# A hybrid transformer block with a mixture of experts: the two transposes of an expert's activation, and the weight splits around them, move one unit

## The chip, the cores and the metric

The kernel runs on one core of a Trainium2 chip. Its time is device microseconds from start to end of one execution. The core has five engines that run their own instruction streams in order: TensorE (PE in the profile), VectorE (DVE), ScalarE (ACT), GpSimd (POOL) and SyncE (SP). They meet through semaphores. All loads of weights are issued by SyncE and carried by the core's 16 DMA engines.

## The reference

One layer on 512 tokens of width 1024, in float32: RMS norm, one input projection, three token mixers side by side (differential attention, mLSTM, cross-attention into 256 memory tokens), gated and summed with a residual. Behind it comes a mixture of experts, and the change touches this last part alone:

```python
logits = xt @ router_w + router_b
top_v, top_i = lax.top_k(logits, 4)                  # 4 of 32 experts for each token
top_w = softmax(top_v)
xs = xt[tok]                                         # the tokens, sorted by expert
h = ragged_dot(xs, w_gate_up, group_sizes) + b_gate_up[e]      # 1024 -> 2 x 1024
gate, up = h[:, :1024], h[:, 1024:]
gate = minimum(gate, 7.0);  up = clip(up, -7.0, 7.0)
a = (up + 1.0) * (gate * sigmoid(1.702 * gate))
y = ragged_dot(a, w_down, group_sizes) + b_down[e]             # 1024 -> 1024
out = segment_sum(y * top_w, tok)
```

## The kernel before

The experts are seated in an order found at run time: those with many tokens are "big" (up to 128 tokens), those with few are "small" (up to 64). Expert 0 and the last are big and have code of their own (`end` for the last); between them a loop runs over 15 pairs, a small expert n = 1, 3, ..., 29 and then a big one n = 2, 4, ..., 30. Fourteen pairs are rounds of the loop, the fifteenth is written out behind it.

An expert's weights are 12 units of 1 MB (128 x 2048 floats), with one buffer `moe_raw` each: positions 0 to 3 are up, 4 to 7 down, 8 to 11 gate. SyncE reloads a position as soon as its last use is counted on the semaphore `s_use`.

A big expert multiplies in float32 by splitting. For each unit ScalarE copies the raw weights into a rounded `moe_hi` (`big_hi`, line 2235, one of six buffers), VectorE subtracts it to get `moe_lo` (`big_lo`, line 2240), and TensorE then does hi x hi, lo x hi and hi x lo products, 12 matmuls (`unit`, lines 2292 to 2294). The offset `off` of `big_hi` and `big_lo` counts units in their order of use: 0 to 3 up, 4 to 7 gate, 8 to 11 down. A small expert needs no split: `small_unit` (line 2306) multiplies the raw unit with 64 tokens.

The stages of neighbouring experts are interleaved. While expert n is on TensorE with its up and gate products, expert n - 1 has its down product between them:

- small n: bias and four small up units; among them the two halves of the previous (big) activation are turned (`turn_a`, line 2389, four 128 x 128 transposes each); four split down units of n - 1; four small gate units, with the gathered tokens of n + 1 turned (`turn_x`) after the second.
- big n: bias and four split up units; among them the one turn of the previous (small) activation; four small down units of n - 1 (`small_unit` on `moe_aTs`); bias and four split gate units with `turn_x` after the second.

`turn_a` needs the activation `moe_a` that VectorE makes in `swiglu` (line 2443) from ScalarE's `silu` (`moe_sg`, line 2426) and VectorE's `clip` (`moe_um`, line 2433). The turned activation sits in PSUM until ScalarE has kept it: `keep_a_small` (line 2462, tile `moe_aTs`) for a small expert, `keep_a_hi` with VectorE's `keep_a_lo` for a big one. ScalarE also scales each down product (`weigh`, `weigh_small`, tile `moe_y`) and keeps the turned tokens (`keep_x_hi`, `keep_x_small`). GpSimd gathers the tokens and adds the results into the output by indirect DMA. No scheduler sets the order: on each engine it is that of the functions `small` and `big` as written, and every engine stops at an instruction whose semaphore isn't there yet, with all that stands behind it.

Of the kernel before, what the change touches and what calls it, by code (L numbers as in the profile page):

```python
# [2178 lines left out]
def stage_moe(K, ctx):  # L2179
# [37 lines left out]
    def nth(b, off):  # L2217

        return b * 12 + off
# [22 lines left out]
    def before(n, off):  # L2242

        if off < 2:
            return count(n - 2, 10 + off)
        if off < 6:
            return count(n - 1, 4 + off - 2)
        if off < 10:
            return count(n, off - 6)
        return count(n, off - 2)  # L2250

    def place(off):

        return (0, 1, 2, 3, 8, 9, 10, 11, 4, 5, 6, 7)[off]

    def big_hi(act, n, off):

        pos = place(off)
        free = None if isinstance(n, int) and n == 0 and off < 6 else before(n, off)
        hi(act, off % 6, pos, n * 16 + 16, free)  # L2260

    def big_lo(dve, b, off):

        lo(dve, nth(b, off), off % 6, place(off))
# [118 lines left out]
    def turn_a(pe, n, h, step=1):  # L2383

        pe.wait_ge(s_a, START + n * 2 + (h + step))
        if not (isinstance(n, int) and n == 0):
            pe.wait_ge(s_aTl, START + n * 2 + (h - 1))
        for k in range(4):
            mm = nc.tensor.transpose(Tb[h][:, k * P:(k + 1) * P], a[:, (4 * h + k) * P:(4 * h + k + 1) * P],  # L2389
                                     K.ident[:])  # L2390
        mm.then_inc(s_aT, step)

    def down_ready(pe, n, h):

        pe.wait_ge(s_aTl, START + n * 2 + (h + 1))
# [138 lines left out]
    with nc.Block(no_gpsimd_drain=True) as block:  # L2534
# [30 lines left out]
        @block.tensor  # L2565
        def _(pe):
            def big_part(n, b, first, banks, par):
                for p in range(4):
                    unit(pe, nth(b, first + p), (first + p) % 6, place(first + p), banks, XTh[par], XTl[par], 2 * p,
                         False, p == 3)  # L2570
                    yield p

            def small_part(n, first, bank):
                for p in range(4):
                    small_unit(pe, first + p, n * 16 + 16, bank, xs_up, 2 * p, False, p == 3)
                    yield p

            def small(n, it):
                up_ready(pe, n)
                small_bias(1, UP[0], 0)  # L2580
                for p in small_part(n, 0, UP[0]):
                    if p in (1, 2):
                        turn_a(pe, n - 1, p - 1)
                for p in range(4):
                    if p % 2 == 0:
                        down_ready(pe, n - 1, p // 2)
                    unit(pe, nth(it, 8 + p), (8 + p) % 6, 4 + p, Yb, aTh, aTl, 2 * p, p == 0, p == 3)
                gate_ready(pe, n)
                small_bias(1, GATE[0], 2)
                for p in small_part(n, 8, GATE[0]):  # L2590
                    if p == 1:
                        turn_x(pe, n + 1)

            def big(n, b, last):
                up_ready(pe, n)
                bias(0, UP, 0)
                for p in big_part(n, b, 0, UP, 0):
                    if p == 2:
                        turn_a(pe, n - 1, 0, 2)
                down_ready(pe, n - 1, 1)  # L2600
                for p in range(4):
                    small_unit(pe, 4 + p, n * 16, Yb[0], xs_down, 2 * p, p == 0, p == 3)
                gate_ready(pe, n)
                bias(0, GATE, 2)
                for p in big_part(n, b, 4, GATE, 0):
                    if p == 1:
                        turn_x(pe, n + 1)

            def end():
                n = NE - 1  # L2610
                place_ = lambda i: (END0 + i, (END0 + i) % 6, END[i][1])
                up_ready(pe, n)
                bias(1, UP, 0)
                for p in range(4):
                    unit(pe, *place_(p), UP, XTh[1], XTl[1], 2 * p, False, p == 3)
                    if p == 1:
                        turn_a(pe, n - 1, 0)
                        turn_a(pe, n - 1, 1)
                for p in range(4):
                    if p % 2 == 0:  # L2620
                        down_ready(pe, n - 1, p // 2)
                    unit(pe, *place_(4 + p), Yb, aTh, aTl, 2 * p, p == 0, p == 3)
                gate_ready(pe, n)
                bias(1, GATE, 2)
                for p in range(4):
                    unit(pe, *place_(8 + p), GATE, XTh[1], XTl[1], 2 * p, False, p == 3)
                turn_a(pe, n, 0)
                pe.wait_ge(s_ys, n * 2)
                for p in range(4):
                    if p == 1:  # L2630
                        turn_a(pe, n, 1)
                    if p % 2 == 0:
                        down_ready(pe, n, p // 2)
                    unit(pe, *place_(12 + p), Yb, aTh, aTl, 2 * p, p == 0, p == 3)

            turn_x(pe, 0)
            first_unit(pe)
            for t in range(TT):
                bias_down(pe, t)
                if t < TT - 1:  # L2640
                    unit(pe, t + 1, t + 1, t + 1, UP, XTh[0], XTl[0], 2 * (t + 1), False, t == 2, 5 if t == 2 else 1)
            turn_x(pe, 1)
            bias(0, GATE, 2)
            for p in big_part(0, 0, 4, GATE, 0):
                pass
            pairs(pe, small, big)
            end()

            def item(i, n):
                base = SPLITS + i * 12  # L2650
                turn_x(pe, n)
                up_ready(pe, n)
                bias(0, UP, 0)
                for p in range(4):
                    unit(pe, base + p, p, p, UP, XTh[0], XTl[0], 2 * p, False, p == 3)
                gate_ready(pe, n)
                bias(0, GATE, 2)
                for p in range(4):
                    unit(pe, base + (4 + p), (4 + p) % 6, 8 + p, GATE, XTh[0], XTl[0], 2 * p, False, p == 3)
                for h in range(2):  # L2660
                    turn_a(pe, n, h)
                down_ready(pe, n, 1)
                for p in range(4):
                    unit(pe, base + (8 + p), (8 + p) % 6, 4 + p, Yb, aTh, aTl, 2 * p, p == 0, p == 3)
            overflow(pe, item)

        @block.scalar
        def _(act):
            def small(n, it):
                for h in range(2):  # L2670
                    silu(act, n - 1, h)
                big_hi(act, n - 1, 8)
                for h in range(2):
                    keep_a_hi(act, n - 1, h)
                for off in (9, 10, 11):
                    big_hi(act, n - 1, off)
                weigh(act, n - 1)
                keep_x_hi(act, n + 1, 0)
                big_hi(act, n + 1, 0)

            def big(n, b, last):
                silu(act, n - 1, 0, 2)
                for off in (1, 2, 3):
                    big_hi(act, n, off)
                keep_a_small(act, n - 1)
                for off in (4, 5):
                    big_hi(act, n, off)
                weigh_small(act, n - 1)
                big_hi(act, n, 6)
                if last:  # L2690
                    keep_x_hi(act, n + 1, 1)
                else:
                    keep_x_small(act, n + 1)
                big_hi(act, n, 7)
# [121 lines left out]
        def _(dve):  # L2816
            def small(n, it):
                for h in range(2):
                    swiglu(dve, n - 1, h)
                big_lo(dve, it, 8)  # L2820
                for h in range(2):
                    keep_a_lo(dve, it, h)
                clip(dve, n, 0, 2)
                for off in (9, 10, 11):
                    big_lo(dve, it, off)
                keep_x_lo(dve, it + 1, 0)
                big_lo(dve, it + 1, 0)

            def big(n, b, last):
                swiglu(dve, n - 1, 0, 2)  # L2830
                for off in (1, 2, 3, 4, 5):
                    big_lo(dve, b, off)
                for h in range(2):
                    clip(dve, n, h)
                big_lo(dve, b, 6)
                if last:
                    keep_x_lo(dve, b + 1, 1)
                big_lo(dve, b, 7)
# [249 lines left out]
```

## Time and profile before

| | |
|---|---|
| median of three runs | 2187.43 us (2186.81 to 2189.25) |
| the profiled execution | 2187.43 us, its span 2185.9 us |
| mean granted TensorE clock | 0.975 |
| TensorE matmul busy | 2062.7 us (94%) |
| TensorE weight loads busy | 1463.1 us (67%) |
| VectorE busy | 1122.6 us (51%) |
| ScalarE busy | 950.0 us (43%) |
| GpSimd busy | 306.3 us (14%) |
| read from HBM, written | 504.91 MB, 19.40 MB |

The expert stage begins near 1100 us, half way. A row of the 40 slices has one digit per 55 us, so the right half of it is this stage. The clock is given as a share of full speed: 1.00 is 2.4 GHz and 0.5 is 1.2 GHz, and a stretch that holds some of both shows a value between. In a timeline a row is start, length, engine, line, operation, output <- inputs, shapes and how many instructions were merged; the square brackets hold the engine's idle time before it and what ended it. "issue" means that the profile shows nothing it waited for.

### The profile page before, as it was taken

Reading aid. Unit: us, or ns where it says so; the run is one execution under the profiler, and the core shown is the slowest. Engines: PE = TensorE matmul, PEld = TensorE weight load, DVE = VectorE, ACT = ScalarE, POOL = GpSimd, SP = SyncE. Lnnn points to the kernel's source line nnn. Section 1 sums busy time; section 2 is a strip of 40 time slices with the busy share of each in tenths; the row PEclk is TensorE's granted clock in tenths of the full one; section 3 lists DMA queues with packets and bytes.
Section 4 is the critical chain, followed back from the end, with each engine's and each line's share of the span. In section 5 each row is a group of like instructions: output and inputs, shape, how many; then the busy total and the mean of one; then the engine's idle time right before and its main releaser. Section 6 shows DMA issues by size and latency. Waiting matters only on the chain. (4 is left out here: it accounts for less than half of the span.)

```text
span 2185.9 us, 28033 instructions
## 1 busy us (share of the span) xinstructions
PE 2062.7 (94%) x9488; PEld 1463.1 (67%) x9488; DVE 1122.6 (51%) x1406; ACT 950.0 (43%) x1334; POOL 306.3 (14%) x398
## 2 busy tenths in 40 slices
PE   6999899999999999999899999999999999999986
PEld 6888677776667888888765555556555555555565
DVE  6777454654444334435654545445455445454464
ACT  5565443334323433224334544444444445354463
POOL 3333100201231000001110111110111101111100
PEclk9999999999999999999799999999999999999998
DMA  4110232320112343335699999999999999999972
GB/s 192 59 58 29 97 116 78 132 78 29 49 39 97 96 135 102 130 96 163 237 399 397 390 395 398 379 392 400 390 386 397 384 394 395 391 387 388 394 288 87
DMA packets 87093, 515.99 MB, mean 236 GB/s; under 512 B 13124, under 2 KB 14148, under 8 KB 36264
## 3 DMA queue, kind: packets, MB, share of 16 engines
q1 hardware_dynamic: 79448, 498.30, 59.2%
q0 software_dynamic: 7296, 16.79, 3.1%
q8 instruction: 37, 0.61, 0.1%
q14 instruction: 24, 0.20, 0.0%
q10 hardware_dynamic: 288, 0.09, 0.0%
HBM read 504.91 MB, written 19.40 MB: 240 GB/s over the span
## 5 line engine op out<-in xcount | busy, mean ns | idle before, releaser
L2240 DVE TENSOR_TENSOR moe_lo<-moe_raw,moe_hi 128x2048 fp32r<-128x2048 f32 x202 | 455.0, 2288 | 231.5 <-ACT moe_hi L2235 229.8
L2235 ACT ACTIVATE moe_hi<-moe_raw 128x2048 fp32r<-128x2048 f32 x200 | 372.8, 1908 | 6.5 <-PEq L136 2.6
L2292 PE MATMUL bank<-moe_hi,moe_XTh 128*128 128x512 f32 x540 | 225.3, 417 | 57.3 <-DVE moe_lo L2240 55.5
L179 DVE TENSOR_TENSOR unit_lo<-unit_raw,unit_hi 128x1024 fp32r<-128x1024 f32 x116 | 145.8, 1264 | 164.3 <-ACT unit_hi L173 163.8
L173 ACT ACTIVATE unit_hi<-unit_raw 128x1024 fp32r<-128x1024 f32 x116 | 122.2, 1059 | 243.7 <-DMA unit_raw<-in_w_units 237.5
L2306 PE MATMUL bank<-moe_raw,moe_XTs 128*64 128x512 f32 x960 | 221.0, 597 | 0.0
L2294 PE MATMUL bank<-moe_hi,moe_XTl 128*128 128x512 f32 x540 | 217.8, 403 | 0.0
L2293 PE MATMUL bank<-moe_lo,moe_XTh 128*128 128x512 f32 x540 | 217.5, 403 | 0.0
L2292 PEld LDWEIGHTS bank<-moe_hi,moe_XTh 128*128 128x128 f32 x540 | 104.3, 193 | 98.3 <-DVE moe_lo L2240 77.8
L2306 PEld LDWEIGHTS bank<-moe_raw,moe_XTs 128*64 128x64 f32 x960 | 64.9, 137 | 119.3 <-issue 119.3
L2514 POOL DMA_INDIRECT out<-moe_y,moe_LS x32 | 49.3, 1540 | 668.6 <-ACT moe_y L2475 392.1
L2294 PEld LDWEIGHTS bank<-moe_hi,moe_XTl 128*128 128x128 f32 x540 | 105.0, 194 | 24.1
L2292 PE MATMUL bank<-moe_hi,moe_aTh 128*128 128x512 f32 x272 | 111.5, 410 | 9.8 <-DVE moe_lo L2240 5.8
L2293 PEld LDWEIGHTS bank<-moe_lo,moe_XTh 128*128 128x128 f32 x540 | 105.1, 195 | 20.3
L2293 PE MATMUL bank<-moe_lo,moe_aTh 128*128 128x512 f32 x272 | 107.8, 396 | 0.0
L2294 PE MATMUL bank<-moe_hi,moe_aTl 128*128 128x512 f32 x272 | 107.4, 395 | 0.0
L2408 DVE TENSOR_TENSOR moe_XTl<-bank,moe_XTh 128x512 fp32r<-128x512 f32 x34 | 21.9, 686 | 165.8 <-ACT moe_XTh L2402 165.8
L2306 PE MATMUL bank<-moe_raw,moe_aTs 128*64 128x512 f32 x480 | 106.3, 595 | 0.0
L1749 PE MATMUL bank<-yH,unit_hi 128*128 128x512 f32 x256 | 99.8, 390 | 2.2 <-DVE mix_da_lo L1640 2.2
L1751 PE MATMUL bank<-yH,unit_lo 128*128 128x512 f32 x256 | 100.0, 391 | 0.0
L393 PE MATMUL bank<-da_slab_hi,xnH 128*128 128x384 f32 x256 | 92.7, 362 | 4.8 <-DVE xnL L214 4.8
L1184 PE MATMUL bank<-xnH,unit_hi 128*128 128x512 f32 x232 | 94.4, 407 | 0.0
(399 smaller groups left out, 3799.4 us busy)
## 6 DMA issues: line engine op xcount, KB each, us to landing
moe_raw<-in_w_moe SPq DMA_DIRECT2D x384, 1024.0 KB, 8.5
unit_raw<-in_w_units SPq DMA_DIRECT2D x116, 512.0 KB, 3.6
da_slab<-in_w_qkv SPq DMA_DIRECT2D x8, 1536.0 KB, 6.8
y_caT<-in_x SPq DMA_DIRECT2D x4, 512.0 KB, 6.1
yda_d<-y_daT SPq DMA_DIRECT2D x1, 2048.0 KB, 6.3
y_daT<-in_blocks_qk SPq DMA_DIRECT2D x1, 2048.0 KB, 12.4
y_daT<-yda_d SPq DMA_DIRECT2D x1, 2048.0 KB, 8.1
y_daT<-in_x SPq DMA_DIRECT2D x1, 2048.0 KB, 8.5
```

What stands on the lines that cost most here:

```text
L173: K.nc.scalar.activation(K.whi[:, i, :], K.wraw[:, i, :], ACT.Copy).then_inc(K.s_whi, 1)
L179: K.nc.vector.tensor_tensor(K.wlo[:, i, :], K.wraw[:, i, :], K.whi[:, i, :].bitcast(F32), ALU.subtract).then_inc(K.s_wlo, 1)
L393: nc.tensor.matmul(bank, xh, wh, start=(k == 0), stop=False)
L1184: nc.tensor.matmul(out, K.whi[:, i, w], K.xnH[:, k, :], start=(k == 0), stop=False)
L1749: nc.tensor.matmul(bank[:], whi[:, i, w], hi[:, x], start=(k0 + k == 0), stop=False)
L1751: mm = nc.tensor.matmul(bank[:], wl, hi[:, x], start=False, stop=(k0 + k == depth - 1))
L2235: nc.scalar.activation(HI[ring][:], RAW[pos][:], ACT.Copy).then_inc(s_hi, 1)
L2240: nc.vector.tensor_tensor(LO[pos][:], RAW[pos][:], HI[ring][:].bitcast(F32), ALU.subtract).then_inc(s_lo, 1)
L2292: nc.tensor.matmul(banks[j][:], xh[:, x], HI[ring][:, w], start=start and kk == 0, stop=False)
L2293: nc.tensor.matmul(banks[j][:], xh[:, x], LO[pos][:, w], start=False, stop=False)
L2294: mm = nc.tensor.matmul(banks[j][:], xl[:, x], HI[ring][:, w], start=False, stop=stop and kk == 1)
L2306: mm = nc.tensor.matmul(half(bank, j), xs(k0 + kk), RAW[pos][:, cut(kk, j)], start=start and kk == 0, stop=stop and kk == 1)
```

## The change

On TensorE `turn_a` is moved by one unit: in a small expert both turns stand after the second small up unit (before: one after the second, one after the third), in a big expert the one turn stands after the second up unit instead of the third. On ScalarE and VectorE the high and low half of the big expert's unit 1 are made at the end of the small expert before it. ScalarE's `keep_a_small` then comes ahead of hi 2 and hi 3 instead of behind them. On VectorE the two clips come one unit earlier. Nothing is added or left out.

```diff
 # TensorE, small(n, it)
                 for p in small_part(n, 0, UP[0]):
-                    if p in (1, 2):
-                        turn_a(pe, n - 1, p - 1)
+                    if p == 1:
+                        turn_a(pe, n - 1, 0)
+                        turn_a(pe, n - 1, 1)
...
 # TensorE, big(n, b, last)
                 for p in big_part(n, b, 0, UP, 0):
-                    if p == 2:
+                    if p == 1:
                         turn_a(pe, n - 1, 0, 2)
...
 # ScalarE, small(n, it), at its end
                 keep_x_hi(act, n + 1, 0)
-                big_hi(act, n + 1, 0)
+                for off in (0, 1):
+                    big_hi(act, n + 1, off)
 
             def big(n, b, last):
                 silu(act, n - 1, 0, 2)
-                for off in (1, 2, 3):
-                    big_hi(act, n, off)
                 keep_a_small(act, n - 1)
-                for off in (4, 5):
+                for off in (2, 3, 4, 5):
                     big_hi(act, n, off)
                 weigh_small(act, n - 1)
...
 # VectorE, small(n, it), at its end
                 keep_x_lo(dve, it + 1, 0)
-                big_lo(dve, it + 1, 0)
+                for off in (0, 1):
+                    big_lo(dve, it + 1, off)
 
             def big(n, b, last):
                 swiglu(dve, n - 1, 0, 2)
-                for off in (1, 2, 3, 4, 5):
+                for off in (2, 3, 4):
                     big_lo(dve, b, off)
                 for h in range(2):
                     clip(dve, n, h)
-                big_lo(dve, b, 6)
+                for off in (5, 6):
+                    big_lo(dve, b, off)
```

ScalarE's stream where a big expert starts (the fifteenth pair, whose code is the loop's without register instructions). `moe_hi` 5682 to 5687 are the six buffers, `moe_raw` 5658 to 5661 the up units 0 to 3, 5666 and 5667 the gate units 0 and 1:

```order
 L2402 ACTIVATE moe_XTh_8157<-bank 128x512 x2
 L2235 ACTIVATE moe_hi_5682<-moe_raw_5658 128x2048
+L2235 ACTIVATE moe_hi_5683<-moe_raw_5659 128x2048
 L2426 ACTIVATE moe_sg<-bank 128x512
-L2235 ACTIVATE moe_hi_5683<-moe_raw_5659 128x2048
+L2462 ACTIVATE moe_aTs<-bank 128x512
 L2235 ACTIVATE moe_hi_5684<-moe_raw_5660 128x2048
 L2235 ACTIVATE moe_hi_5685<-moe_raw_5661 128x2048
-L2462 ACTIVATE moe_aTs<-bank 128x512
 L2235 ACTIVATE moe_hi_5686<-moe_raw_5666 128x2048
 L2235 ACTIVATE moe_hi_5687<-moe_raw_5667 128x2048
```

hi 1 has moved ahead of the silu, and `moe_aTs`, which waits for TensorE's turn, from behind hi 3 to ahead of hi 2.

TensorE's stream at the same place, from the end of up unit 1 (`moe_hi` 5683) to the start of unit 2 (5684):

```order
 L2293 MATMUL bank<-moe_lo_5671,moe_XTh_8157 128x512
 L2294 MATMUL bank<-moe_hi_5683,moe_XTl_8159 128x512
+L2389 MATMUL bank<-ident,moe_a 128x128 x4
 L2292 MATMUL bank<-moe_hi_5684,moe_XTh_8157 128x512
 L2293 MATMUL bank<-moe_lo_5672,moe_XTh_8157 128x512
```

The four transposes of the turn now stand between the two units; their former place was at the end of unit 2.

VectorE's stream of the same pair, from the keeping of the tokens to gate unit 1 (`moe_lo` 5670 to 5673 are up, 5678 and 5679 gate units 0 and 1):

```order
 L2240 TENSOR_TENSOR moe_lo_5670<-moe_raw_5658,moe_hi_5682 128x2048
+L2240 TENSOR_TENSOR moe_lo_5671<-moe_raw_5659,moe_hi_5683 128x2048
 L2443 SCALAR_TENSOR_TENSOR moe_a<-moe_sg,moe_um 128x512
-L2240 TENSOR_TENSOR moe_lo_5671<-moe_raw_5659,moe_hi_5683 128x2048
 L2240 TENSOR_TENSOR moe_lo_5672<-moe_raw_5660,moe_hi_5684 128x2048
 L2240 TENSOR_TENSOR moe_lo_5673<-moe_raw_5661,moe_hi_5685 128x2048
 L2240 TENSOR_TENSOR moe_lo_5678<-moe_raw_5666,moe_hi_5686 128x2048
+L2433 TENSOR_SCALAR moe_um<-bank 128x512 x2
 L2240 TENSOR_TENSOR moe_lo_5679<-moe_raw_5667,moe_hi_5687 128x2048
-L2433 TENSOR_SCALAR moe_um<-bank 128x512 x2
```

lo 1 has moved ahead of the swiglu, and the two clips ahead of the low half of gate unit 1.

## Rows read from the trace of the kernel before

**Rows 1.** The page: busy tenths of TensorE and DMA in 40 slices

```profile
PE   6999899999999999999899999999999999999986
...
DMA  4110232320112343335699999999999999999972
```

**Rows 2.** Stretches from turn to turn; columns: busy us (instructions) per engine, clock, DMA, GB/s

```profile
1165.20:1232.80 67.60, 63.89 (x282) 38.25 (x281) 33.37 (x22) 30.86 (x27) 8.31 (x10) 0.97 1.00 389
...
1300.35:1366.30 65.95, 62.24 (x282) 37.11 (x281) 33.37 (x22) 30.88 (x28) 8.57 (x10) 1.00 1.00 398
...
1969.70:2037.20 67.50, 63.84 (x282) 37.89 (x281) 33.37 (x22) 30.87 (x27) 7.85 (x10) 0.97 1.01 391
```

**Rows 3.** TensorE's waits over the expert stage, 1150 to 2100 us

```profile
PE bank L2292 <- DVE moe_lo L2240: 49.7, 43, 2.2
```

**Rows 4.** SyncE's waits in one pair, 1500 to 1566 us

```profile
SPq L2227 <- PE bank L2294: 32.1, 12, 4.7
SPq L2227 <- PE bank L2306: 16.9, 12, 2.3
```

**Rows 5.** The raw weight tiles in one pair: time from issue to landing

```profile
DMA to landing us min/median/max: 6.3/7.8/11.0
```

**Rows 6.** Transfers of one pair, and its best stretch of 3 us

```profile
DMA packets 3876, 26.02 MB, mean 394 GB/s; under 512 B 570, under 2 KB 570, under 8 KB 829
...
1518.00:1521.00 3.00, 3.00 (x14) 1.99 (x11) 2.28 (x3) 3.00 (x3) 0.00 (x0) 1.00 1.02 426
```

**Rows 7.** ScalarE's timeline around the big expert's start: start us, us, instruction

```profile
1536.93 1.91 ACT L2235 ACTIVATE moe_hi<-moe_raw 128x2048 fp32r<-128x2048 f32 x1
1539.60 0.60 ACT L2426 ACTIVATE moe_sg<-bank 128x512 f32<-128x512 f32 x1 [0.76 <-PE bank L2306]
1540.10 5.51 ACT L2235 ACTIVATE moe_hi<-moe_raw 128x2048 fp32r<-128x2048 f32 x3
1550.66 0.60 ACT L2462 ACTIVATE moe_aTs<-bank 128x512 f32<-128x512 f32 x1 [5.05 <-issue]
1551.16 3.70 ACT L2235 ACTIVATE moe_hi<-moe_raw 128x2048 fp32r<-128x2048 f32 x2
```

**Rows 8.** VectorE's timeline, same place

```profile
1538.88 2.29 DVE L2240 TENSOR_TENSOR moe_lo<-moe_raw,moe_hi 128x2048 fp32r<-128x2048 f32 x1 [0.51 <-ACT moe_hi L2235]
...
1542.03 6.69 DVE L2240 TENSOR_TENSOR moe_lo<-moe_raw,moe_hi 128x2048 fp32r<-128x2048 f32 x3 [0.23 <-ACT moe_hi L2235]
```

**Rows 9.** TensorE's timeline, same place

```profile
1541.22 0.50 PE L2292 MATMUL bank<-moe_hi,moe_XTh 128*128 128x512 f32 x1 [1.15 <-DVE moe_lo L2240]
...
1544.38 0.50 PE L2292 MATMUL bank<-moe_hi,moe_XTh 128*128 128x512 f32 x1 [0.17 <-DVE moe_lo L2240]
...
1549.98 0.60 PE L2389 MATMUL bank<-ident,moe_a 128*128 128x128 f32 x4
1553.28 7.09 PE L2306 MATMUL bank<-moe_raw,moe_aTs 128*64 128x512 f32 x32
```

**Rows 10.** Line 2462 (ScalarE keeps the turned activation of a small expert)

```profile
L2462 ACT ACTIVATE moe_aTs<-bank x15: 597/597/598, 1148.4 to 2086.1; 128x512 f32<-128x512 f32 x15
...
  issue: 76.0, 15
```

**Rows 11.** TensorE's timeline in the small expert, at down unit 1

```profile
1521.87 0.50 PE L2292 MATMUL bank<-moe_hi,moe_aTh 128*128 128x512 f32 x1 [0.22 <-DVE moe_lo L2240]
```

**Rows 12.** Stretches of 3 us behind a wait of 2.20 us

```profile
1572.00:1575.00 3.00, 2.67 (x8) 2.15 (x9) 0.27 (x1) 0.00 (x0) 0.00 (x0) 0.71 0.99 415
1575.00:1578.00 3.00, 3.00 (x11) 1.52 (x12) 0.00 (x0) 0.96 (x1) 0.29 (x1) 0.72 0.94 396
```

**Rows 13.** The tail: the chain at its longest wait, and a stretch there

```profile
2155.92 3.82 issue
...
2160.51 0.43 PE bank L2293
...
2157.80:2161.20 3.40, 1.46 (x4) 1.20 (x5) 1.84 (x2) 0.00 (x0) 0.00 (x0) 0.50 0.00 0
```

## The prediction

> **What bounds the kernel now.** I read the slices of the page first [rows 1]. The reader should see that from the middle of the span on two things look full together: TensorE is busy nine tenths, and the 16 DMA engines are too. The share alone can't say which of them sets the pace, and the change is worth something different under each, so that is settled first. All of the change lies in the expert stage, in its 15 pairs of a small and a big expert (experts 1 to 30).
>
> The table by stretches [rows 2] is cut at the same instruction of each pair. It has 13 whole pairs: four last 66.0 us at a granted clock of 1.00, and nine last 67.5 to 67.6 us at 0.97, with the same instruction counts. So the stage is strictly periodic and what happens in one pair happens 15 times.
>
> Next the waits. Over 950 us of this stage TensorE has one kind of wait, for VectorE's `moe_lo` (the low half of a weight unit): 49.7 us in 43 times [rows 3]. It never waits for a transfer, and neither ScalarE nor VectorE has a landing among its releasers. SyncE, which issues the loads, waits each of 24 times in a pair for a matmul that frees a buffer [rows 4]. A transfer lands 6.3 to 11.0 us after its issue [rows 5]. So the loads follow the matmuls. A pair moves 26.02 MB, and in its best 3 us stretch the transfers ran at 426 GB/s [rows 6]; at that rate a pair would need 26.02 / 0.426 = 61.1 us. The chain is therefore ScalarE `moe_hi` (the rounded copy), VectorE `moe_lo`, TensorE's unit, with loads some 5 us per pair away from being the bound. The Trainium skill ("Perfetto Trace Analysis", Roofline and Identifying the Most-Contended Engine) likewise holds the occupancy of 16 DMA engines to be misleading and puts one core's ceiling at about 435 GB/s; that would make it an estimate of 59.8 us a pair, and the trace's 426 lies under that ceiling. It makes rival A less likely and leaves the sum alone.
>
> **The part that decides: ScalarE's order in the big expert.** I follow the pair that begins its big expert at 1539 us. Before, with the four up units called 0 to 3:
>
> - ScalarE makes hi 0 at 1536.93, the silu at 1539.60, hi 1 to 3 from 1540.10, each 1.80 us after the last ((5.51 - 1.91) / 2), and then stands idle 5.05 us until the activation of the previous expert has been turned by TensorE; it keeps that (`moe_aTs`) at 1550.66 and goes on with hi 4 at 1551.16 [rows 7].
> - VectorE makes lo 0 at 1538.88 and lo 1 to 3 from 1542.03, 2.20 us apart ((6.69 - 2.29) / 2) [rows 8].
> - TensorE starts unit 0 at 1541.22 (after a wait of 1.15), unit 1 at 1544.38 (0.17), turns `moe_a` at 1549.98 after unit 2, and starts the next expert half, the small down product, at 1553.28 [rows 9]. Two units from 1544.38 to 1549.98 are 2.80 each; the turn with unit 3 is 3.30, so the turn itself is 0.50.
>
> The 5.05 us of idle ScalarE recur 15 times, 76.0 us in all [rows 10]. They cost nothing before, as hi 1, 2 and 3 stood ahead of them. The change keeps hi 1 ahead (it goes to the end of the small expert) but puts hi 2 and hi 3 behind `moe_aTs`. It also moves the turn one unit forward, which makes that wait shorter, though not short enough. Step by step after the change:
>
> 1. hi 0 is where it was, at 1536.93, so unit 0 still starts at 1541.22; the 1.15 stays.
> 2. hi 1 starts at 1538.73 and ends at 1540.64. lo 1 starts right behind lo 0, at 1538.88 + 2.20 = 1541.08, and ends at 1543.37. Unit 1 can start at 1541.22 + 2.80 = 1544.02: the wait of 0.17 and the stagger before it go, a gain of 0.36.
> 3. The turn comes after unit 1, at 1544.02 + 2.80 = 1546.82. Silu (about 1 us later than before) and swiglu are done well ahead: swiglu follows lo 1, which ends at 1543.37.
> 4. ScalarE starts `moe_aTs` 0.68 after the turn's start as it does now (1550.66 - 1549.98): 1547.50. hi 2 starts 0.50 later: 1548.00, and ends at 1549.91.
> 5. lo 2 starts 0.04 after hi 2, takes 2.29, and ends at 1552.24. Unit 2, which in the old order ran at 1547, starts 0.06 later (1544.38 against lo 1's 1542.03 + 2.29): 1552.30.
> 6. TensorE had finished its turn at 1547.32. It idles 1552.30 - 1547.32 = 4.98 us: a new wait.
> 7. hi 3 ends by 1549.80 + 1.91 = 1551.71 and lo 3 by 1549.95 + 2.20 + 2.29 = 1554.4, before unit 3 is due at 1555.1. The down product starts at 1552.30 + 5.60 = 1557.90 instead of 1553.28: **4.6 us later**.
>
> From there nothing gives it back: the gate units, weigh, the keeping of the next tokens and the 2.2 us wait at the last gate unit are all released by TensorE's own progress, and move with it. Queued behind the waiting hi 2 on ScalarE are hi 3, 4, 5 and the scaling of the previous result (weigh_small), and behind lo 2 on VectorE lo 3, lo 4 and then the two clips. The clips wait for unit 3 and lo 5 now comes behind them, about 1559.3 to 1561.6; gate unit 1 needs lo 5 only at about 1568, so that edit costs nothing, and would cost up to 2.3 us if the down product (7.09 us) did not stand between. POOL and SyncE only wait for uses and turns; the loads get slack. 15 x 4.6 = 69 us.
>
> **The small expert's edits.** There both turns now stand after unit 1. The second one, and with it ScalarE's next copies, come about 1.7 us earlier. But lo 9 stays behind the clip of the last up unit, which TensorE finishes when it did, so the wait in front of down unit 1 stays at 0.22 [rows 11]. I take 0; the bounds are -0.22 and +0.22, that is 3 us either way over 15.
>
> **The clock.** No row of this stage has a TensorE wait of 5 us, so what it does to the clock needs bounds. A wait of 2.20 us at the last gate unit is followed in nine of the 13 pairs by a stretch at the low level, 1.2 GHz, and such a pair is 67.55 - 66.0 = 1.55 us longer [rows 2]. In one of them the clock is 0.71 and 0.72 in two stretches of 3 us right behind the wait [rows 12]. The nearest longer wait is in the tail: 3.82 us, behind which a matmul took 0.43 us on the chain and the granted clock was 0.50 in a stretch of 3.4 us [rows 13]. So I expect the fall behind every one of the new waits, at 1.55 us each: 15 x 1.55 = 23 us. The lower bound is 0 (all of the low stretch falls into the idle time), the upper 2.4 us, if the low level lasts one and a half times as long (1.5 x 1.55). The page "TensorE: Matmul & The Clock Gate" of the Trainium skill (Terms) reckons the penalty as the low time times the missing share of clock. From rows 12 the low time is 2 x 3 x (0.29 + 0.28) = 3.4 us, which would make 1.7 each and 2.6 us more in all; the pairs' own difference, 1.55, decides here.
>
> **The sum.** 69 + 23 = 92 us. The profiled execution took 2187.43 us (span 2185.9), which is also the median of the three runs, so the forecast is 2187.4 + 92 = 2279 us.
>
> **Rivals.**
>
> A. *The loads set the pace, and the wait is hidden.* For it speaks the DMA share of 1.00 in every pair [rows 2]. Then a TensorE that waits 5 us would only let transfers catch up, and the time would stay at 2187 us, not slower. It would decide if a pair's loads needed 70.6 us or more by themselves. Against it: 61.1 us at the best rate seen, and no wait for a landing anywhere. 3 in 100.
>
> B. *The wait comes, the clock stays.* The idle time and the low stretch coincide. 2187.4 + 69 = 2256 us. Against it stand nine pairs of 13 and the tail. 12 in 100.
>
> C. *The low level lasts longer behind a longer wait.* At 2.4 us each: 2187.4 + 69 + 36 = 2292 us. For it: in the tail matmuls ran slow after part of a low stretch had already passed idle. 11 in 100.
>
> D. *The wait is shorter than reckoned*, because ScalarE's queue picks up `moe_aTs` and hi 2 faster after the turn, or the turn is released sooner; half of it left gives 15 x 2.3 + a fall in nine of 15, 15 us: 2237 us. Against it: the delays 0.68, 0.50, 0.04 and 0.06 are copied from the same rows. 4 in 100.
>
> The forecast itself has 70 in 100. The range of 2253 to 2291 us leaves out A, D and the outer half of C, about 12 to 15 in 100. About 0.2%, 4 us, is what a measurement can tell from no change: faster 1 in 100, within it 3, slower 96.
>
> **What would show it.** In the profile after: the pairs between 70.5 and 72.5 us; a TensorE wait for `moe_lo` of about 5 us, 15 times, so that this line of waits grows from 49.7 to some 120 us; ScalarE's idle time before `moe_aTs` near 6 us, and a new idle time of VectorE before lo 2; hi 2 starting about 0.5 us behind `moe_aTs`; the DMA share under 0.95 and landings no slower. The forecast is wrong if unit 2 starts right after the turn, if the pair stays at 66 to 67.5 us with the wait present (A), or if the pair is 70.6 us at an unchanged clock (B). The tail after the pairs should be the same to 1 us.

## The result, and the profile after

The changed kernel took 2282.51 us (median of 4 runs, 2278.28 to 2285.19), the kernel before, beside it, 2187.12 us (4 runs, 2184.33 to 2189.25). The ratio is 1.0435, 95% interval 1.0414 to 1.0456: 95 us slower, where 92 were forecast.

The page of the profile after; its slices answer to those of before [rows 1]:

```profile
span 2282.1 us, 28033 instructions
PE 2089.6 (92%) x9488; PEld 1487.5 (65%) x9488; DVE 1121.6 (49%) x1406; ACT 947.4 (42%) x1334; POOL 300.8 (13%) x398
...
PEclk9999999999999999997999999999999999999998
DMA  4110332311113424254999999899999898898962
```

The same instructions, and TensorE is busy 27 us longer with them (2089.6 against 2062.7): those are matmuls at the low clock. DMA is no longer at 9 throughout, so it isn't what got slower.

Stretches of the kernel after, cut from turn to turn like [rows 2] (length, then busy us and instructions of TensorE, its weight loads, VectorE, ScalarE, GpSimd, then clock, DMA share, GB/s):

```profile
1171.70:1246.00 74.30, 65.88 (x282) 39.89 (x281) 33.27 (x22) 30.62 (x27) 7.75 (x10) 0.93 0.92 353
1246.00:1318.30 72.30, 63.88 (x282) 38.76 (x281) 33.27 (x22) 30.66 (x27) 7.76 (x10) 0.95 0.95 365
...
2052.10:2126.60 74.50, 66.08 (x282) 40.00 (x281) 33.27 (x22) 30.65 (x27) 8.14 (x10) 0.93 0.90 348
```

The pairs alternate between 72.3 and 74.4 us, 73.46 on the mean of 13, against 67.08 before: 6.38 us a pair, 96 us over 15, which is the difference of the spans (2282.1 - 2185.9 = 96.2). Nothing outside the pairs moved by more than 1 us: the last pair's small down product starts at 2088.76 before and 2184.62 after, 97.1 and 97.5 us from the end.

Where in the pair it went is seen on the three engines at the start of a big expert. ScalarE, where [rows 7] stood:

```profile
1648.54 3.71 ACT L2235 ACTIVATE moe_hi<-moe_raw 128x2048 fp32r<-128x2048 f32 x2
1652.15 0.59 ACT L2426 ACTIVATE moe_sg<-bank 128x512 f32<-128x512 f32 x1
1659.09 0.60 ACT L2462 ACTIVATE moe_aTs<-bank 128x512 f32<-128x512 f32 x1 [6.35 <-issue]
1659.59 7.30 ACT L2235 ACTIVATE moe_hi<-moe_raw 128x2048 fp32r<-128x2048 f32 x4
```

VectorE, where [rows 8] stood:

```profile
1650.48 4.53 DVE L2240 TENSOR_TENSOR moe_lo<-moe_raw,moe_hi 128x2048 fp32r<-128x2048 f32 x2 [0.51 <-ACT moe_hi L2235]
1654.94 0.68 DVE L2443 SCALAR_TENSOR_TENSOR moe_a<-moe_sg,moe_um 128x512 f32<-128x512 f32 x1
1661.52 6.69 DVE L2240 TENSOR_TENSOR moe_lo<-moe_raw,moe_hi 128x2048 fp32r<-128x2048 f32 x3 [5.90 <-ACT moe_hi L2235]
```

TensorE, where [rows 9] stood:

```profile
1652.83 0.50 PE L2292 MATMUL bank<-moe_hi,moe_XTh 128*128 128x512 f32 x1 [1.15 <-DVE moe_lo L2240]
...
1658.41 0.60 PE L2389 MATMUL bank<-ident,moe_a 128*128 128x128 f32 x4
...
1663.86 0.80 PE L2292 MATMUL bank<-moe_hi,moe_XTh 128*128 128x512 f32 x1 [4.86 <-DVE moe_lo L2240]
...
1664.46 0.63 PE L2293 MATMUL bank<-moe_lo,moe_XTh 128*128 128x512 f32 x1
...
1669.71 0.39 PE L2294 MATMUL bank<-moe_hi,moe_XTl 128*128 128x512 f32 x1
...
1672.07 7.09 PE L2306 MATMUL bank<-moe_raw,moe_aTs 128*64 128x512 f32 x32
```

Read them in a ring. Units 0 and 1 run from 1652.83 without a gap, then the turn at 1658.41. ScalarE keeps it at 1659.09 and only then makes hi 2; lo 2 comes at 1661.52 and unit 2 at 1663.86, after a new wait of 4.86 us. A matmul behind it takes 0.63 us until 1669.5 and 0.39 after that. The granted clock (third column from the end) says the same:

```profile
1662.00:1665.00 3.00, 1.14 (x3) 0.94 (x4) 3.00 (x2) 3.00 (x3) 0.00 (x0) 0.59 0.88 369
1665.00:1668.00 3.00, 3.00 (x9) 2.32 (x8) 3.00 (x2) 1.89 (x2) 0.00 (x0) 0.50 0.31 131
1668.00:1671.00 3.00, 3.00 (x12) 2.43 (x11) 0.21 (x1) 0.00 (x0) 0.00 (x0) 0.77 0.34 44
```

The totals of the stage: TensorE's waits, where [rows 3] had 49.7 us, ScalarE's idle time before `moe_aTs`, where [rows 10] had 76.0, and the time to landing, where [rows 5] had 6.3 to 11.0:

```profile
PE bank L2292 <- DVE moe_lo L2240: 122.5, 56, 4.9
```

```profile
  issue: 95.4, 15
```

```profile
DMA to landing us min/median/max: 4.7/7.8/11.6
```

### The profile page after: what moved, and what is told of

Same layout as the page of the kernel before. It is cut to its first block, busy times and chain, and to the rows that moved or that the text cites. A ratio compares the mean times of both kernels' runs of the same rounds, so it can differ in the third digit from the quotient of the medians.

```text
span 2282.1 us, 28033 instructions
## 1 busy us (share of the span) xinstructions
PE 2089.6 (92%) x9488; PEld 1487.5 (65%) x9488; DVE 1121.6 (49%) x1406; ACT 947.4 (42%) x1334; POOL 300.8 (13%) x398
## 4 chain that ended last, share of the span: by engine, by line
PE 32%; ACT 7%; DVE 7%; issue 6%; ACTq 0%; POOL 0%; POOLq 0%
PE bank L2306 9%; PE bank L2292 7%; DVE moe_lo L2240 7%; ACT moe_hi L2235 6%; PE bank L2294 6%; PE bank L2293 6%; PE bank L2327 1%; PE bank L2336 1%; PE bank L2389 0%; PE bank L2322 0%; ACT moe_XTh L2402 0%; ACT moe_XTs L2417 0%; ACTq L2234 0%; DVE moe_um L2433 0%; ACT moe_aTh L2450 0%
## 5 line engine op out<-in xcount | busy, mean ns | idle before, releaser
L2292 PE MATMUL bank<-moe_hi,moe_XTh 128*128 128x512 f32 x540 | 236.2, 437 | 128.1 <-DVE moe_lo L2240 128.1
L2294 PE MATMUL bank<-moe_hi,moe_XTl 128*128 128x512 f32 x540 | 228.1, 422 | 0.0
L2293 PE MATMUL bank<-moe_lo,moe_XTh 128*128 128x512 f32 x540 | 227.2, 421 | 0.0
L2292 PEld LDWEIGHTS bank<-moe_hi,moe_XTh 128*128 128x128 f32 x540 | 111.5, 206 | 168.9 <-DVE moe_lo L2240 145.9
L2306 PEld LDWEIGHTS bank<-moe_raw,moe_XTs 128*64 128x64 f32 x960 | 66.1, 137 | 126.4 <-issue 126.4
L2294 PEld LDWEIGHTS bank<-moe_hi,moe_XTl 128*128 128x128 f32 x540 | 111.1, 206 | 26.2
L2293 PEld LDWEIGHTS bank<-moe_lo,moe_XTh 128*128 128x128 f32 x540 | 112.6, 209 | 23.1
L2481 ACT ACTIVATE moe_y<-bank,moe_LS 64x512 f32<-64x512 f32 x30 | 20.6, 686 | 181.6 <-PE bank L2306 181.2
```

The costliest lines, as they stand in the source:

```text
L2292: nc.tensor.matmul(banks[j][:], xh[:, x], HI[ring][:, w], start=start and kk == 0, stop=False)
L2293: nc.tensor.matmul(banks[j][:], xh[:, x], LO[pos][:, w], start=False, stop=False)
L2294: mm = nc.tensor.matmul(banks[j][:], xl[:, x], HI[ring][:, w], start=False, stop=stop and kk == 1)
L2306: mm = nc.tensor.matmul(half(bank, j), xs(k0 + kk), RAW[pos][:, cut(kk, j)], start=start and kk == 0, stop=stop and kk == 1)
```

## The experiments

The pairs are told apart below by the starts of the bias matmuls and turns in TensorE's timeline, on the mean of the 13 whole pairs of each profile. A pair has two places at which the clock can fall: behind the 2.2 us wait at the last gate unit ("gate"), and behind a wait among the big expert's up units ("up"). "Big up" is the time from the big expert's first bias to its small down product.

| kernel | pair, no fall | pair, mean | big up | falls at gate | falls at up | median us |
|---|---|---|---|---|---|---|
| before | 66.0 | 67.08 | 13.95 | 9 of 13 | 0 | 2187 |
| after | none | 73.46 | 20.87 | 7 | 13 | 2282.5 |
| hi 2 and 3 ahead | 65.23 | 65.59 | 13.48 | 3 | 0 | 2163.4 |
| hi 2 ahead | none | 70.04 | 15.86 or 17.46 | 13 | 7 | 2233.3 |
| wait filled | 70.36 | 71.66 | 18.59 | 11 | 0 | 2255.3 |
| small turns alone | 65.67 | 66.40 | 13.92 | 6 | 0 | 2177.0 |
| gate wait filled | 65.99 | 65.99 | 13.94 | 0 | 0 | 2172.6 |

### Is it ScalarE's order?

```diff
                 silu(act, n - 1, 0, 2)
+                for off in (2, 3):
+                    big_hi(act, n, off)
                 keep_a_small(act, n - 1)
-                for off in (2, 3, 4, 5):
+                for off in (4, 5):
                     big_hi(act, n, off)
```

> The changed kernel with one edit: ScalarE makes hi 2 and hi 3 ahead of keeping the turned activation (moe_aTs) again; the turns, the early unit 1 and the clips stay as changed. Theory 1 (the loss is ScalarE's order): the wait of 4.9 us in front of up unit 2 and the slow clock behind it are gone, TensorE waits under 0.3 us there, and as unit 1 starts 0.36 us earlier and the small expert is 0.3 us shorter, a pair takes 66.5 us on the mean against 67.1 before: 2187 - 15 x 0.63 = 2178 us. Rival (the earlier turn itself, or VectorE's clips, hold the up units): the wait stays and the time is over 2240 us.

Measured: 2163.4 us (2162.41 to 2166.21), against 2186.18 beside it, ratio 0.9894 (0.9879 to 0.9909). The whole loss is gone, and the kernel is 23 us faster than before. Two pairs, and TensorE at the start of a big expert:

```profile
1162.60:1229.50 66.90, 63.33 (x282) 38.29 (x281) 33.27 (x22) 30.66 (x27) 7.95 (x10) 0.97 1.01 396
1229.50:1294.70 65.20, 61.63 (x282) 37.23 (x281) 33.28 (x22) 30.66 (x27) 8.05 (x10) 1.00 1.01 400
```

```profile
1270.04 0.50 PE L2292 MATMUL bank<-moe_hi,moe_XTh 128*128 128x512 f32 x1 [1.15 <-DVE moe_lo L2240]
1275.62 0.60 PE L2389 MATMUL bank<-ident,moe_a 128*128 128x128 f32 x4
1281.64 7.09 PE L2306 MATMUL bank<-moe_raw,moe_aTs 128*64 128x512 f32 x32
```

The early turn stands where the change put it, unit 2 follows it without a wait, and from unit 0 to the down product it is 11.60 us instead of 12.06. The rival, that the turn's place or the clips hold the units, falls. The gain was forecast at 9 us and is 23. The pair without a fall is 65.23, not 65.4 (66.5 less the share of falls of the kernel before, 1.1), and only 3 of 13 pairs have a fall at the gate instead of 9: the second part, 6/13 x 1.55 x 15 = 11 us, was in no expectation.

The edit in the other direction, ScalarE's new order with the old place of the turn, was not tried: the turn would stand behind unit 2, unit 2 needs hi 2, and hi 2 would wait for the turn, so neither could go on.

### Does the loss follow the number of copies behind the wait?

```diff
                 silu(act, n - 1, 0, 2)
+                big_hi(act, n, 2)
                 keep_a_small(act, n - 1)
-                for off in (2, 3, 4, 5):
+                for off in (3, 4, 5):
```

> The changed kernel with hi 2 alone ahead of the turned activation and hi 3 behind it. Theory 1: unit 2 starts right after the turn, unit 3 waits 2.2 us for lo 3 and starts 1.8 us later than before. Pair without the clock 66.0 - 0.3 + 1.8 = 67.5 us. The clock: a wait of 2.2 us costs 1.57 us about six times in ten, at both places of the pair: 69.4 us, that is +35 us on before, 2222 us. If every wait at the up units cost 2.3 us of clock whatever its length, it would be 71 us a pair and 2242 us. Rival (the earlier turn holds the units): over 2240 us with the wait in front of unit 2.

Measured: 2233.3 us (2231.56 to 2233.93), ratio 1.0213 (1.0197 to 1.0228): 11 us above the expectation, and 9 under the alternative. Two pairs:

```profile
1446.50:1517.30 70.80, 65.14 (x281) 39.40 (x280) 33.27 (x22) 30.64 (x27) 9.33 (x10) 0.95 0.97 372
1517.30:1586.50 69.20, 63.54 (x281) 38.07 (x280) 33.27 (x22) 30.64 (x27) 8.22 (x10) 0.98 0.98 380
```

and the up units of one of them:

```profile
1488.71 0.50 PE L2292 MATMUL bank<-moe_hi,moe_XTh 128*128 128x512 f32 x1 [1.15 <-DVE moe_lo L2240]
1494.29 0.60 PE L2389 MATMUL bank<-ident,moe_a 128*128 128x128 f32 x4
1499.76 0.50 PE L2292 MATMUL bank<-moe_hi,moe_XTh 128*128 128x512 f32 x1 [2.09 <-DVE moe_lo L2240]
```

The wait is 2.09 where 2.2 was reckoned, now in front of unit 3, at the same distance from the turn (5.47 us; 5.45 after the change). Without falls a pair would be 69.2 - 1.6 = 67.6, against 67.5 expected. Most of the miss is again the clock: 20 falls in 13 pairs (all 13 at the gate, 7 at the up units) instead of 16. One fall here costs 17.46 - 15.86 = 1.60 us.

### How much of the loss is the clock?

```diff
                     if p == 1:
                         turn_a(pe, n - 1, 0, 2)
+                        fill(20)
...
+            def fill(times):
+                for _ in range(times):
+                    nc.tensor.matmul(Tb[1][:], XTh[0][:, 0:P], K.moe_bias[:, 0:HF], start=True, stop=True)
```

> The changed kernel with 20 matmuls more behind the turn in each big expert, into a bank nobody reads, 0.23 us each, 4.6 us: they fill the wait for lo 2 and nothing waits for them. Theory 1 (4.56 us of the 6.4 us per pair are the wait, 2.3 us of it the clock behind it): the units behind the wait run at 0.23 us a matmul, a pair takes 66.0 - 0.3 + 4.6 + 0.9 for the old wait's clock = 71.2 us: 2187 + 62 = 2249 us. Rival (the granted clock has no part, the rest is from elsewhere): 2282 us or more.

Measured: 2255.3 us (2254.49 to 2257.95), ratio 1.0318 (1.0303 to 1.0334). More work and 27 us less time than the changed kernel. Two pairs, with 20 instructions more:

```profile
1594.40:1664.80 70.40, 66.56 (x302) 40.99 (x301) 33.27 (x22) 30.65 (x27) 8.04 (x10) 1.00 0.96 369
1664.80:1736.70 71.90, 68.06 (x302) 41.90 (x300) 33.27 (x22) 30.65 (x27) 8.19 (x10) 0.98 0.95 366
```

In one of them, with the 20 added matmuls (L2575 is their line in this kernel):

```profile
1640.93 4.83 PE L2575 MATMUL bank<-moe_bias,moe_XTh 128*128 128x512 f32 x20
1646.04 0.50 PE L2292 MATMUL bank<-moe_hi,moe_XTh 128*128 128x512 f32 x1 [0.28 <-DVE moe_lo L2240]
```

A wait of 0.28 us is left in front of unit 2, and no fall comes behind it. The big up part takes 18.59 us in every pair: 18.59 - 13.95 = 4.64 us is the wait's own price, and 20.87 - 18.59 = 2.28 us is the clock's. The 6 us above the expectation are once more the gate: 11 of 13 pairs have the fall there, where the changed kernel has 7. That also makes the 27 us: 15 x 2.28 = 34, less 4/13 x 1.55 x 15 = 7.

### Where does the unforecast gain in the small expert come from?

```diff
                 for p in small_part(n, 0, UP[0]):
-                    if p in (1, 2):
-                        turn_a(pe, n - 1, p - 1)
+                    if p == 1:
+                        turn_a(pe, n - 1, 0)
+                        turn_a(pe, n - 1, 1)
```

> The kernel before with only the small expert's edit: both turns behind its second up unit. Theory 1 (two turns in a row cost TensorE 0.3 us a pair less, as the trace of the changed kernel shows): 2187 - 4.5 = 2183 us, a ratio of 0.998, with 15 intervals from bias to bias of 20.7 us instead of 21.0. Rival (that 0.3 us comes from the other edits): no change, 2187 us.

Measured: 2177.0 us (2176.66 to 2180.56), ratio 0.9961 (0.9947 to 0.9975). This edit alone gains 9 us. Two pairs:

```profile
1426.60:1493.90 67.30, 63.60 (x281) 38.17 (x280) 33.27 (x22) 30.75 (x27) 9.62 (x10) 0.97 1.00 389
1493.90:1559.60 65.70, 61.99 (x282) 37.22 (x281) 33.28 (x22) 30.75 (x27) 8.53 (x10) 1.00 1.01 398
```

From bias to bias the small expert takes 20.70 us instead of 21.00, as after the full change: 4.5 us over 15 pairs. The rest is that 6 of 13 pairs have a fall instead of 9, 3/13 x 1.55 x 15 = 5.4 us.

### What does the old wait cost?

```diff
                 for p in big_part(n, b, 4, GATE, 0):
                     if p == 1:
                         turn_x(pe, n + 1)
+                    if p == 2:
+                        fill(9)
```

> The kernel before with 9 matmuls more in the wait at the last gate unit of each big expert, into a bank nobody reads (9 x 0.23 = 2.1 us of a wait of 2.2). Theory 1 (each of the nine or ten slow stretches costs 1.56 us and comes from that wait): no stretch of low clock in the pairs, all pairs at 66.0 us, 2187 - 15 = 2172 us. Rival (the low clock comes from elsewhere, or the extra work delays the last unit): pairs of 67.5 us stay, 2187 us or more.

Measured: 2172.6 us (2170.28 to 2175.15), against 2189.47 beside it, ratio 0.9924 (0.9906 to 0.9943). The first and the last of the 13 pairs:

```profile
1165.00:1230.90 65.90, 64.23 (x290) 38.74 (x289) 33.37 (x22) 30.88 (x27) 8.60 (x10) 1.00 1.01 399
...
1956.80:2022.80 66.00, 64.33 (x290) 38.77 (x289) 33.37 (x22) 30.88 (x27) 8.70 (x10) 1.00 1.01 398
```

All 13 pairs take 65.97 to 66.01 us at a clock of 1.00. The fall comes from that wait and from nothing else in the pair.

### How far were the loads from being the bound?

Three kernels take the waits themselves away. The first is the kernel before with this edit (and the same on VectorE):

```diff
-                big_hi(act, n, 6)
+                for off in (6, 7):
+                    big_hi(act, n, off)
                 if last:
                     keep_x_hi(act, n + 1, 1)
                 else:
                     keep_x_small(act, n + 1)
-                big_hi(act, n, 7)
```

> The kernel before with one edit of order: in the big expert hi 7 and lo 7 (the last gate unit) are made ahead of keeping the next expert's turned tokens instead of behind it. Theory 1 (the chain ScalarE, VectorE, TensorE sets the pair): the wait of 2.20 us at the last gate unit goes, and with it the slow stretches that followed it in 9 of 13 pairs (1.56 us each, 1.08 on the mean): a pair takes 67.1 - 2.2 - 1.1 = 63.8 us, 2187 - 49 = 2138 us. Rival (the loads set the pace, DMA share 1.00): a pair can't go under 65.4 us, its 26.02 MB at the 398 GB/s of the quickest pairs before: 2161 us or more, with TensorE waiting for landings.

The second has it on top of the kernel with hi 2 and hi 3 ahead:

> The first experiment's kernel (hi 2 and hi 3 ahead again, 2163 us) with hi 7 and lo 7 ahead of the tokens as well. Theory 1: pairs of 65.2 - 2.2 = 63.0 us with no slow clock, 2187 - 15 x 4.05 = 2126 us. Rival (the loads set the pace below): 65.4 us a pair or more, and waits for landings.

The third makes hi 0, hi 1, lo 0 and lo 1 ahead of keeping the tokens as well:

```diff
-                keep_x_hi(act, n + 1, 0)
                 for off in (0, 1):
                     big_hi(act, n + 1, off)
+                keep_x_hi(act, n + 1, 0)
```

> As the one before, and hi 0, hi 1 and lo 0, lo 1 of the big expert are made ahead of keeping its turned tokens. Theory 1: the wait of 1.15 us at up unit 0 goes too, pairs of 61.9 us, 2187 - 15 x 5.2 = 2109 us. Rival (the loads set the pace): the pairs stop at a floor that their 26.02 MB give: 65.4 us at 398 GB/s, 61.1 us at the 426 GB/s of the best 3 us; the same time as the run before would show the floor, with a DMA share of 1.00 and engines that wait for landings.

Measured: 2158.9 us (ratio 0.9865, 0.9849 to 0.9881), 2157.2 us (0.9860, 0.9844 to 0.9876) and 2156.1 us (0.9851, 0.9835 to 0.9868). Three orders with 63.5, 62.7 and 61.3 us in their first pairs end at one time, 21, 31 and 47 us above what theory 1 gave and close to the 2161 us that the rival gave the first: its floor. Only it is ScalarE, not TensorE, that waits for landings. It shows inside each run. The first of the three kernels, an early and a later pair:

```profile
1225.00:1288.50 63.50, 62.00 (x282) 37.18 (x280) 33.31 (x23) 30.87 (x27) 9.08 (x10) 1.00 1.02 404
1612.70:1678.80 66.10, 62.38 (x281) 37.09 (x280) 33.18 (x23) 31.25 (x27) 9.45 (x10) 1.00 1.01 394
```

For four pairs it runs as theory 1 has it, at 63.5 us. From the sixth on a pair takes 65.9 to 66.1 us again. Its loads over its first pair, 190 us on, and in the later pair:

```profile
DMA to landing us min/median/max: 11.1/12.4/16.8
...
DMA to landing us min/median/max: 19.1/22.1/24.5
...
DMA to landing us min/median/max: 22.7/24.3/26.9
```

A load lands ever later, as TensorE asks for them faster than they come, until ScalarE has to wait for them. Its waits for landings over the stage, 1150 to 2080 us, of which the kernel before had none:

```profile
ACT moe_hi L2235 <- DMA moe_raw<-in_w_moe: 116.3, 57, 6.4
```

And those of the third kernel, with an early and a late pair of it:

```profile
ACT moe_hi L2235 <- DMA moe_raw<-in_w_moe: 144.7, 94, 8.9
```

```profile
1161.90:1223.10 61.20, 60.98 (x281) 37.38 (x280) 33.05 (x23) 31.00 (x27) 9.98 (x10) 1.00 1.02 407
1615.30:1681.30 66.00, 62.87 (x282) 38.62 (x281) 32.64 (x23) 31.43 (x27) 10.58 (x10) 0.97 1.00 392
```

A pair's loads and gathers take about 65.8 us, at 394 and 392 GB/s in the two late pairs shown (up to 404 in others) and a DMA share of 1.00 to 1.01. The early pairs moved 404 to 408 GB/s, and the first pair of the kernel with the gate wait filled, which doesn't press on the loads, moved 406. Why the rate is higher there stays open, so the floor is known to some half a microsecond. Of the 30 us gained over the kernel before, 15 x (67.08 - 65.8) = 19 us are the step down to this floor, and the rest is what the first pairs run under it while the buffers that had been loaded ahead run down and the rate is higher. The third kernel was the fastest of all, 2156 us, but the intervals of the three overlap.

The first experiment's kernel, with hi 2 and 3 ahead, is already at the edge of this floor. ScalarE waits in it for landings too, though little, and from an early pair to a late one the median time to landing grows from 9.8 us to 16.4, at pairs of 65.23 us without a fall:

```profile
ACT moe_hi L2235 <- DMA moe_raw<-in_w_moe: 15.0, 16, 2.5
...
DMA to landing us min/median/max: 14.0/16.4/19.7
```

## Why the prediction was right, point by point

**ScalarE's order in the big expert: 4.6 us a pair, measured 4.64.** This is the step that decided, and it held in each of its links. Unit 1 without a wait, turn 5.58 us after unit 0 (5.60 reckoned), unit 2 at 5.45 us behind the turn's start (5.48), the wait 4.86 (4.98). hi 2 alone ahead moved the wait by one unit and left its distance from the turn, and hi 2 and 3 ahead removed it.

**The signs.** The wait (4.86 us, its line at 122.5), ScalarE's idle time (6.35), the DMA share (0.90 to 0.95 in the three pairs shown) and the unchanged tail came about as forecast. The pairs did not: 70.5 to 72.5 us were given, and they average 73.46. The forecast's own sum asked for 67.08 + 92 / 15 = 73.2; the sign had been reckoned from a pair of 66.0 us, without the old falls.

**The clips and lo 5: nothing.** The gate part takes the same time before and after, 7.02 us for the small down product and 6.03 from the gate's bias to the turn.

**The small expert: 0 with bounds of 0.22, measured a gain of 0.30.** This step missed. It looked at ScalarE and VectorE behind the turns, where indeed nothing changed (the 0.22 wait is still there), and not at TensorE itself. The timelines, first before and then after:

```profile
1179.04 0.66 PE L2389 MATMUL bank<-ident,moe_a 128*128 128x128 f32 x4
1179.62 1.94 PE L2306 MATMUL bank<-moe_raw,moe_XTs 128*64 128x512 f32 x8
...
1258.27 1.09 PE L2389 MATMUL bank<-ident,moe_a 128*128 128x128 f32 x8
1259.29 3.65 PE L2306 MATMUL bank<-moe_raw,moe_XTs 128*64 128x512 f32 x16
```

Two turns in a row take 1.02 us to the next product, where two single ones took 0.58 and 0.59; that is half of the 0.30. The other half is in the 16 products behind them, which took 1.87 and 1.86 us in two groups of 8 (the second from 1182.08 to 1183.94) and take 3.59 in one. Why a second group costs 0.14 more no run shows. The whole is worth 4.5 us, and the experiment with this edit alone shows it.

**The clock behind the new wait: 1.55 us each, measured 2.28.** This term of the sum was sized too small; 15 x 0.73 = 11 us. The place was right: the fall comes behind each of the new waits. I had taken the price of the nearest frequent wait, 2.2 us long. Behind 4.9 us of idle the low level lasted longer: the three stretches above hold 2.46 + 3.0 + 1.38 = 6.8 us of it, of which some 5.5 us fell on matmuls, and behind the 2.2 us wait it was 3.4 us [rows 12]. The upper bound of 2.4 us, and rival C, were nearly right on the size. The page "TensorE: Matmul & The Clock Gate" of the Trainium skill (Terms) charges the low time at the missing share; for 5.5 us on matmuls that makes an estimate of 2.75 us. The big up part of that pair takes 21.12 us against 18.59 with the wait filled, 2.53 us; in the shorter kind of pair it is 20.58, 1.99 us. So the trace roughly agrees, once the low time that fell on the idle engine is left out.

**The old wait's falls: taken as unchanged, measured 7 in 13 pairs for 9.** That gives back 2/13 x 1.55 x 15 = 4 us. It was no term of the sum at all.

So the sum by its parts is 15 x 4.64 = 70, less 4.5, plus 34 for the new falls, less 4, which is 95.5, where the forecast had 69 + 0 + 23 + 0 = 92. The total is closer than its terms: two misses of 4 us each offset most of the one of 11.

**What bounds the kernel.** Rival A was rightly held unlikely for this change, and slower is the direction in which it can't help. But the reasoning for it was wrong. I worked a floor of 61.1 us a pair from the best 3 us of transfers, 426 GB/s [rows 6], and concluded that the loads had 5 us to spare. Run to the floor, a pair's loads need 65.8 us: the average of 394 GB/s over a pair, which stood in the same view, with a share of 1.00 was already near the most that could be had (392 to 404 in the late pairs at the floor, 408 in an early one). The share had been discounted as misleading, and here it was not. The kernel before ran 0.2 to 1.7 us above it. None of its engines waited for a weight to land and its DMA share of 1.00 was genuine, both at once. The rival's condition, 70.6 us of loads a pair, is still far off. The ceiling of about 435 GB/s in the Trainium skill ("Perfetto Trace Analysis", Roofline) was not reached in the mean of any pair here; the highest is 408 GB/s, in an early pair of the last kernel.

## What to carry to other kernels

An idle time in front of an instruction is harmless only for what stands ahead of it; before work is moved behind it, follow that work to the engine that sets the pace. And a wait of the pace-setting engine is priced with the clock that falls behind it, which grew with the wait here: 0 or 1.6 us behind 2.2, and 2.3 us on the mean behind 4.9, each time.

How much room transfers have is better read from the mean rate at a full share, not from the best short stretch, and is shown only by a kernel that asks for more.

## What the runs showed of the hardware

- The same wait of 2.2 us at the gate is followed by a stretch at the low level in some pairs only, and in how many differs between kernels that leave this wait as it is: 3 of 13 with hi 2 and 3 ahead, 6 with the small turns alone, 9 before, 7 in the changed kernel (every second pair), 11 with the new wait filled, all 13 with hi 2 ahead. These kernels differ in the length of a pair, but no run shows that the length is the cause. So an edit that saved a fraction of a microsecond a pair in one place came with up to 11 us in another. Why these counts and not others stays open; they were counted, each in one profile, not predicted.
- Matmuls that compute nothing used made the program faster, twice: 27 us with 20 of them per pair in the new wait, 17 us with 9 in the old one.
